# A two-block transformer step: order of gate and modulation products beside the scan, later modulation rows, and per-chunk waits in the feed-forward projection

### Which function is being tuned?

```python
def first_block(x, ...):                       # 256 tokens, 1024 features, 2 layers
    for l in range(DEPTH):
        h = rms_norm(x, norm_mix_w[l])
        x = x + hybrid_mixer(h, w_in[l], ...)
        h = rms_norm(x, norm_ffn_w[l])
        x = x + conv_glu_ffn(h, ffn_w_up[l], ffn_conv_w[l], ffn_conv_b[l], ffn_w_down[l])
    return rms_norm(x, norm_final_w)

def hybrid_mixer(h, w_in, ...):
    (q, k, v, qi, ki, wi, z, xbc, dt_raw, g_attn, g_ssd) = jnp.split(h @ w_in, offsets, axis=-1)
    a = dsa_attention(q, k, v, qi, ki, wi)
    b = mamba2_branch(z, xbc, dt_raw, ...)     # scan over 2 chunks, 4 groups of heads
    merged = jax.nn.sigmoid(g_attn) * (a @ w_proj_attn) + jax.nn.sigmoid(g_ssd) * (b @ w_proj_ssd)
    return merged @ w_out

def conv_glu_ffn(h, w_up, conv_w, conv_b, w_down):
    u = causal_dwconv(h @ w_up, conv_w, conv_b)
    gate, val = u[..., :FFN_DIM], u[..., FFN_DIM:]
    return (jax.nn.silu(gate) * val) @ w_down

def second_block(x, c, ctx, c_ctx, w_ada, b_ada, ...):   # attention and experts, 2 layers
    mod_l = (silu(c) @ w_ada[l] + b_ada[l])[:, None, :]  # shifts, scales and gates of block two
    mod_c = (silu(c_ctx) @ w_ada[l] + b_ada[l])[None, None, :]
    sh1, sc1, g1, sh2, sc2, g2 = jnp.split(mod_l, 6, axis=-1)
    ...
```

### What was edited?

It does three things. The order of the steps beside the scan, and of their weight tiles in the plan, becomes ada 4, ada 5, the two token tiles of the first gate product, ada 6, ada 7, the two of the second. The first half of the second feed-forward projection waits, ahead of each of its three weight tiles, for that tile's last channel only. The list of small pieces begins with five empty items where it had one.

```diff
@@ -446,7 +446,7 @@
             bank.free = [use(t, bank.t[:, 0:n], self.mt)]
             yield
 
-    def tokens_out(self, tiles, xT, n_tiles, deps, use, cols=None):
+    def tokens_out(self, tiles, xT, n_tiles, deps, use, of=None):
 
 
         banks = [self.banks.next() for _ in range(n_tiles)]
@@ -458,7 +458,7 @@
 
             @self.block.tensor
             def _(pe):
-                for due in self.due(pe, landed, *deps):
+                for due in self.due(pe, landed, *(deps if of is None else of(a))):
                     pe.wait_ge(*due)
                 for t in range(n_tiles):
                     if a == 0:
@@ -768,8 +768,8 @@
     return w
 
 
-SSD_ORDER = (("z", 0), ("gs", 0), ("z", 1), ("ada", 4), ("gs", 1), ("z", 2),
-             ("z", 3), ("ada", 5), ("ada", 6), ("ada", 7))
+SSD_ORDER = (("z", 0), ("ada", 4), ("z", 1), ("ada", 5), ("gs", 0), ("z", 2), ("ada", 6), ("z", 3), ("ada", 7),
+             ("gs", 1))
 
 
 def plan_first(K, l):
@@ -1418,10 +1418,9 @@
                                           .then_inc(K.act.sem, 1))
                     gm[n, t] = K.mg
                     return K.mg
+                for j in (4 + 2 * n, 5 + 2 * n):
+                    yield from ada.steps(j)
                 yield from K.tokens_steps(("gs", l, n), xT, TT, hdeps, use_gate)
-                yield from ada.steps(4 + n)
-            for j in (6, 7):
-                yield from ada.steps(j)
         pipeline([group(g) for g in range(GROUPS)], 2, beside(), 2)
 
         added = {}
@@ -1659,7 +1658,7 @@
                 return K.mg
             return add
         aT = lambda k, t: actT[:, k, t * P:(t + 1) * P]
-        K.tokens_out([("fd", l, 0, k) for k in range(3)], aT, TT, done, add_of(0))
+        K.tokens_out([("fd", l, 0, k) for k in range(3)], aT, TT, [], add_of(0), lambda a: [done[min(8 * a + 7, FCH - 1)]])
         K.tokens_by_tile([("fd", l, 1, k) for k in range(3)], aT, TT, done, add_of(1),
                          lambda t, a: following.ready(following.first) if (t, a) == (1, 1) else None)
         K.noted()
@@ -2837,7 +2836,7 @@
         def modulated(l):
             self.mods[l] = modulation_columns(K, l, self.rows[l], self.both[l], self.cols, self.fetched[l], self.loaded)
         quiet = lambda: None
-        K.rest += [quiet, lambda: modulated(0), lambda: modulated(1), lambda: norm(0), lambda: norm(1), quiet, quiet,
+        K.rest += [quiet] * 5 + [lambda: modulated(0), lambda: modulated(1), lambda: norm(0), lambda: norm(1), quiet, quiet,
                    lambda: turn(0), quiet, lambda: turn(1)]
 
     def latent_rows(self, diag, stat):
```

### Where does the old version spend its time?

One profiled execution on the slowest core, in us unless ns is written; L12 is line 12 of the kernel. 1 busy time (PEld: TensorE's weight loads), 2 busy tenths in 40 slices (PEclk: granted clock), 3 DMA queues, 4 the chain that ended last, 5 costly groups with the idle time before them and its releaser, 6 DMA issues. The chain is left out here.

```text
span 3260.0 us, 34241 instructions
## 1 busy us (share of the span) xinstructions
PE 2927.1 (90%) x13990; PEld 1738.8 (53%) x13990; DVE 1055.1 (32%) x2733; ACT 579.5 (18%) x1276; POOL 200.1 (6%) x367
## 2 busy tenths in 40 slices
PE   7899999999899998999999799999929987888984
PEld 4476557854476555865576555445414554333331
DVE  3443333423433433522454422122141243111112
ACT  1322311101321311101252100000000231000000
POOL 0000040000000000000000000000020020000001
PEclk9999999999999999999999799999959998999997
DMA  6255356344245446642211199999953224999995
GB/s 228 71 187 207 129 172 243 129 146 155 79 153 215 146 144 219 207 151 78 87 69 61 41 415 428 428 427 427 420 186 107 82 66 168 428 427 428 421 428 233
DMA packets 183270, 720.06 MB, mean 221 GB/s; under 512 B 16032, under 2 KB 25216, under 8 KB 158016
## 3 DMA queue, kind: packets, MB, share of 16 engines
q1 hardware_dynamic: 163600, 667.51, 52.3%
q0 software_dynamic: 19216, 50.24, 4.8%
q10 hardware_dynamic: 288, 0.01, 0.0%
HBM read 694.02 MB, written 25.53 MB: 221 GB/s over the span
## 5 line engine op out<-in xcount | busy, mean ns | idle before, releaser
L2329 PE MATMUL bank<-wslot,xgT 128*64 128x512 f32 x1040 | 479.6, 616 | 81.5 <-DMA wslot<-in_moe_w_up 72.9
L517 PE MATMUL bank<-h1T,wslot 128*128 128x256 f32 x2176 | 481.0, 383 | 0.0
L2330 PE MATMUL bank<-wslot,xgT 128*64 128x512 f32 x1040 | 480.3, 617 | 0.0
L517 PEld LDWEIGHTS bank<-h1T,wslot 128*128 128x128 f32 x2176 | 416.7, 192 | 59.4 <-issue 2.1
L2329 PEld LDWEIGHTS bank<-wslot,xgT 128*64 128x64 f32 x1040 | 142.6, 142 | 356.8 <-issue 356.8
L2346 DVE TENSOR_TENSOR hid<-gs,bank 64x512 f32<-64x512 f32 x65 | 67.7, 1042 | 527.7 <-ACT gs L2340 527.7
L2384 PE MATMUL bank<-wslot,aT 128*64 128x512 f32 x1040 | 230.3, 595 | 1.5 <-DVE aT L591 1.5
L2304 PE MATMUL bank<-sel,hT 128*128 128x128 f32 x1600 | 191.2, 280 | 20.4 <-DVE sel L2283 20.4
L2304 PEld LDWEIGHTS bank<-sel,hT 128*128 128x128 f32 x1600 | 184.9, 195 | 45.8 <-issue 25.2
L2330 PEld LDWEIGHTS bank<-wslot,xgT 128*64 128x64 f32 x1040 | 142.5, 142 | 16.4 <-issue 16.4
L2384 PEld LDWEIGHTS bank<-wslot,aT 128*64 128x64 f32 x1040 | 72.8, 137 | 135.3 <-issue 131.8
(11 more groups left out here) (374 smaller groups left out, 3492.2 us busy)
## 6 DMA issues: line engine op xcount, KB each, us to landing
wslot<-in_moe_w_gate SPq DMA_DIRECT2D x65, 2048.0 KB, 16.8
wslot<-in_moe_w_up SPq DMA_DIRECT2D x65, 2048.0 KB, 12.4
wslot<-in_moe_w_down SPq DMA_DIRECT2D x65, 2048.0 KB, 13.8
wslot<-in_w_in SPq DMA_DIRECT2D x36, 2048.0 KB, 8.7
wslot<-in_w_ada SPq DMA_DIRECT2D x24, 2048.0 KB, 8.1
wslot<-in_ffn_w_up SPq DMA_DIRECT2D x20, 2048.0 KB, 9.2
y_rows<-yo POOLq DMA_DIRECT2D x130, 128.0 KB, 7.7
wslot<-in_w_proj_ssd SPq DMA_DIRECT2D x8, 2048.0 KB, 7.8
```

Of the source, the lines that this page charges most:

```text
L517: ins = pe.matmul(b.t[:, 0:width], w[:, k, j * P:(j + 1) * P], xT(k), start=(k == 0), stop=(k == kc - 1))
L2329: pe.matmul(bk.t[other, :], xt.t[:, k, mine], wg[:, k, :], start=(k == 0), stop=(k == KD - 1))
L2330: ins = pe.matmul(bk.t[mine, :], xt.t[:, k, mine], wu[:, k, :], start=(k == 0), stop=(k == KD - 1))
```

### How long did it take before?

| | |
|---|---|
| median of three runs | 3262.22 us (3258.53 to 3264.95) |
| the profiled execution's own time | 3261.8 us |
| its span in the trace | 3260.0 us |
| PE (TensorE) busy | 2927.1 us, 90% |
| DVE (VectorE) busy | 1055.1 us, 32% |
| ACT (ScalarE) busy | 579.5 us, 18% |
| mean granted TensorE clock | 0.951 |

### What was predicted before the run?

TensorE was taken to set the pace in the first block, its gaps counting in full. Rows 10.2, projection 5.6 and scan 6 net sum to about 22 us faster, giving 3240 us, range 3229 to 3251.

### Did it help?

Run time went down by 1.1%.

The kernel takes 3225.73 us (median; 3224.24 to 3227.70), the kernel before beside it 3260.52 us: a ratio of 0.9889, 95% interval 0.9875 to 0.9904, so 34.8 us less.

The account below looks back on a forecast made before the run.

Parts of the forecast that it names:

- Modulation rows: Layer 1, transposition of the modulation rows: four more steps ahead hide the 8.25 us wait and about 2 us of lower clock; 10.2 us.
- Second projection: Second feed-forward projection, both layers: waiting by weight tile removes the 2.81 us wait for the last activations; 5.6 us.
- Scan, waits hidden: Both scans: a wide step hides four 1.62 us waits and the end waits on normed rows, 2.21 and 1 us; 9.7 us.
- Scan, price of the short step: Scan, the wide step's old place: a short modulation step hides less VectorE work, costing about 1 us, four times.
- Scan, the sigmoid ahead of the norm: ScalarE in the scans: the wide step's sigmoid stands ahead of the norm, costing 1 us in each of four places.
- Scan, the clock: Slow stretches in the scans should partly go where wide work follows earlier; 4 us over both layers.
- The rival: Scan: longer narrow work lowers the clock before wide products, 7 us each, plus sigmoid waits; 3276 us; slower given 0.02.

### Why was the prediction right in direction and too small?

**The main cause.** All three parts remove idle time of the engine that sets the pace, and the clock that the idle time had cost comes back with it. Done one at a time, the order of the products beside the scan gave 17.3 us (3242.99 us against 3260.32), the modulation rows turned four steps later 8.6 us (3251.68), the waits by weight tile 5.6 us (3254.69); together 34.8 us. The forecast was 22 us: 10.2 for the rows, 5.6 for the projection, 6 for the scan. The first two terms were right, the third was nearly three times too small. Three steps inside it failed: the lower clock in and behind the scans was put at 4 us and was about 11.5 us, the delay by the sigmoids at 4 us and did not come, and the waits behind the short steps at 4 us and were 2.4 us.

**Modulation rows: right.** The prediction took the wait of 8.25 us, in which TensorE stood in front of the transposition of the modulation rows in layer 1, and 2 us of lower clock behind it. With this part alone the stretch from the first feature step of layer 1 to the end of the last fell from 166.9 to 156.8 us, and the step behind the transposition from 5.51 to 3.72 us.

**Second projection: right, slightly low.** The prediction took the wait of 2.81 us for the last activations as gone in both layers. The channels of the last weight tile were ready in time, and no wait came up inside. In layer 1 the 88 records took 39.56 us behind the wait and 37.93 us without it: 1.6 us more that the prediction had left out, though it had counted the same effect for the modulation rows.

**Scan, waits hidden: right.** The prediction put a wide gate product where TensorE waited. The four waits of 1.62 us and the ones of 0.96 and 2.21 us for the normed rows are gone, 9.7 us.

**Scan, price of the short step: too high.** The prediction took 1 us for each of four places where a short modulation step stands in the wide one's old place. The state products (the rows that wait for `brow`) stand 0.99 us instead of 0.38: 0.6 each, 2.4 instead of 4. The last wait of each scan grew too, from 1.75 and 1.49 to 1.91 us.

**Scan, the sigmoid ahead of the norm: did not come.** The sigmoid that follows each wide gate product was expected to hold up the norm on ScalarE, priced at 1 us in each of four places, 4 us. The rows of ScalarE and VectorE after the change, around the first wide product of layer 0 (which ends at 337.4), show why:

```profile
330.28 1.28 ACT L1417 ACT_TABLE_LOAD   x1
337.43 0.60 ACT L1417 ACTIVATE xc<-bank 128x512 f32<-128x512 f32 x1 [5.87 <-PE bank L442]
337.93 0.62 ACT L535 ACTIVATE zs<-xs 128x512 f32<-128x512 f32 x1
338.45 0.19 ACT L535 ACTIVATION_READ_ACCUMULATOR zs<-xs 128x1 f32 x1
338.66 1.28 ACT L539 ACT_TABLE_LOAD   x1
339.95 0.29 ACT L539 ACTIVATE stat<-stat,eps 128x1 f32<-128x1 f32 x1
...
340.48 0.49 DVE L557 TENSOR_SCALAR xs<-xs,stat 128x512 f32<-128x512 f32 x1
341.42 0.49 DVE L557 TENSOR_SCALAR xs<-xs,stat 128x512 f32<-128x512 f32 x1
```

The sigmoid's table load ran at 330.28, while the product was still under way; only the sigmoid (0.60), the squares and one table load of 1.28 us came behind it. The first normed rows were there at 340.97, before TensorE had done the 4.6 us of chunk and state products that stand between, and its transpositions began at 341.67 without a wait. The Trainium skill, in "ScalarE: Activation LUTs", section "What ACT_TABLE_LOAD costs", gives 1283 ns for a table load, and the trace agrees with 1.28 us. In the same section the Trainium skill adds a drain of about 1380 ns to each switch of tables, and no such time shows here: the load at 338.66 follows a row that ends at 338.64, and the next row begins at 339.95.

The new order also takes three instructions and about 4 us off ScalarE in each scan (115 instructions and 51.3 us before, 112 and 47.1 us now), as the sigmoid no longer stands ahead of the decay exponentials, which had to load their table again behind it. That did not shorten the path: the old wait of 1.62 us was as long in front of the groups that had no sigmoid there.

So the waits of the scans fell by 6.6 us (20.78 to 14.14), where the prediction's terms (9.7 less 4 less 4) left 1.7.

**Scan, the clock: the largest miss.** For the clock that comes back with the waits the prediction put down 4 us. The rows of the kernel before already held more. This is its timeline of TensorE in layer 0, behind the first wait of 1.62 us (whose chunk products took 6.39 us instead of 3.68):

```profile
350.24 2.02 PE L1369 MATMUL bank<-xdec,xbcT 128*128 128x512 f32 x2
352.06 1.92 PE L572 MATMUL bank<-const,xs 128*128 128x128 f32 x8
353.76 7.70 PE L442 MATMUL bank<-wslot,h1T 128*128 128x512 f32 x16
...
425.62 2.02 PE L1369 MATMUL bank<-xdec,xbcT 128*128 128x512 f32 x2
427.43 1.92 PE L572 MATMUL bank<-const,xs 128*128 128x128 f32 x8
```

The same forms take 1.08, 1.04 and 7.03 us at 2.4 GHz (granted clock 1.00); where they take 2.02 and 1.92 the granted clock is 0.50, which is 1.2 GHz. Over both slow stretches the rows are 8.9 us above their full-clock times in layer 0, and PE's busy time in this scan fell by 8.6 us with the new order. With 0.8 us in the scan of layer 1 and 1.9 us in the projection behind it there were about 11.5 us to be had. With the new order alone both scans ran at a clock of 1.00 and took 129.88 us, and both projections behind them 27.70 us. Waits (6.6 us) and clock (11.5 us) together are 18 us, near the 17.3 us measured. In the profiled execution of the whole change 1.7 us were given back in layer 0, where the projection behind the scan took 29.40 us instead of 27.70.

**What made the clock fall.** Idle time of TensorE, at the places where it fell. With 1.95 us of useless narrow products put in front of each 1.62 us wait, in the old order, the slow stretches inside the scan of layer 0 were gone, though no wide product was added, and the kernel took 3254.88 us, 5.3 us less than before. With useless wide products there instead they were gone too, and 28.1 us of them cost 16.8 us. With one wide product and one short step exchanged, which took away only the first of the two waits in each layer, the slow stretch behind the first wait of layer 0 went and the one behind the second stayed. In both kernels with useless products waits of 2.2 and 1.6 to 1.7 us stood at the end of the scan of layer 0, and the projection behind them lost 2.4 us. The Trainium skill has, in "TensorE: Matmul & The Clock Gate", section "What's actually happening", that the clock is gated by how busy the engine has been recently; the traces agree, as rows at half clock stand behind pauses and went when the pause was filled.

**The rival.** The strongest way to end slower was a clock that falls in the longer run of narrow work just before the wide products. It did not come: all eight wide products of the two scans took 7.03 us. A run of narrow work without idle time kept its clock here.

**What stays open.** Why equal pauses differ. Before the change a wait of 1.62 us was followed by slow rows in layer 0 and by none inside the scan of layer 1, with the same products around it, and so it was in all three profiles with the old order and nothing added (the kernel before, the one with only the modulation rows later, the one with only the projection's waits changed). After the whole change the wait of 1.91 us at the end of the scan was followed by a slow projection in layer 0 (29.40 us) and not in layer 1 (27.70). So a pause is not enough by itself. No run changed only the moment of a pause, and the useless products moved what follows them as well as filling the pause, so what picks the layer is not shown.

### What carries over to other kernels?

Price a wait of the pace-setting engine with the slow rows behind it: compare each row there with the same form elsewhere, and add the difference to the idle time. Here 6.6 us less idle time in the two scans came with 9.6 us less busy time for the same products (8.6 and 1.0 us). When steps can change places, put the long ones of other work where the engine would stand still, and let each product wait for its own inputs only.

### What was not expected of the hardware?

Useless work made the kernel faster: four added steps of narrow products, 1.95 us each, in front of waits of 1.62 us took 5.3 us off the time, as 9 us of lower clock went with the waits. And a short pause can cost clock: in layer 0 of the kernel before, 1.62 us of idle time was followed by about 10 us at the lower level (from the rows at 344.06 to the product at 353.76), while behind the same pause in layer 1 the clock stayed at the upper level.
